# Feed-forward taps, gelu and product: one instruction for two tiles instead of one for each

**Profile.** The page is one execution under the profiler, slowest core; times in us unless marked ns, Lnnn a source line. Parts: engine busy times, 40 slices in busy tenths (PEclk is TensorE's granted clock), DMA queues, the critical chain, the costliest instruction groups (busy, mean ns, idle before and its releaser), DMA issues.

```text
span 4449.4 us, 85161 instructions; the slowest of 8 cores (4435.1 to 4449.4 us)
## 1 busy us (share of the span) xinstructions
PE 4295.5 (97%) x28988; PEld 2568.3 (58%) x28988; DVE 2478.4 (56%) x4917; ACT 2098.0 (47%) x4254; POOL 462.0 (10%) x875
## 2 busy tenths in 40 slices
PE   6889999998999999999999999999999999999988
PEld 3456556564555555555555555555655665555655
DVE  4556555465466556545655655655654575565554
ACT  3644544454464454445444444544644455354353
POOL 1011011111010001010000101100010110100010
PEclk8999999999999999999999999999999999999999
DMA  9589668689766576556656647556664665665654
GB/s 182 105 144 158 108 110 137 108 136 161 142 96 100 90 149 100 85 96 100 95 91 99 98 85 157 96 92 130 116 100 85 109 107 96 100 100 94 124 100 92
DMA packets 158814, 497.50 MB, mean 112 GB/s; under 512 B 22464, under 2 KB 46976, under 8 KB 158400
## 3 DMA queue, kind: packets, MB, share of 16 engines
q0 software_dynamic: 125424, 454.22, 62.8%
q1 hardware_dynamic: 32976, 37.84, 2.9%
HBM read 928.58 MB, written 17.78 MB: 213 GB/s over the span
## 4 chain that ended last, share of the span: by engine, by line
PE 90%; DMA 3%; DVE 3%; ACT 2%; issue 2%; POOL 0%; DVEq 0%; SPq 0%; ACTq 0%; POOLq 0%
PE ps L671 27%; PE ps L495 25%; PE ps L711 14%; PE ps L804 5%; PE ps L766 5%; PE ps L786 5%; PE ps L538 2%; DMA sb_wbuf<-wl 2%; PE ps L649 1%; PE ps L487 1%; DMA sb_wbuf<-wada 1%; DVE sb_G L1235 1%; PE ps L654 1%; PE ps L552 1%; ACT sb_h L880 0%
## 5 line engine op out<-in xcount | busy, mean ns | idle before, releaser
L671 PE MATMUL ps<-sb_h,sb_wbuf 128*128 128x384 bf16 (+3 forms) x8096 | 1274.5, 319 | 29.2 <-ACT sb_h L897 11.6
L495 PE MATMUL ps<-sb_h,sb_wbuf 128*128 128x384 bf16 (+5 forms) x7872 | 1248.6, 315 | 22.4 <-ACT sb_G L1104 8.2
L671 PEld LDWEIGHTS ps<-sb_h,sb_wbuf 128*128 128x128 bf16 x8096 | 777.5, 97 | 516.4 <-issue 41.3
L495 PEld LDWEIGHTS ps<-sb_h,sb_wbuf 128*128 128x128 bf16 x7872 | 740.6, 97 | 486.5 <-issue 41.7
L1433 DVE SCALAR_TENSOR_TENSOR sb_wk<-ps,sb_sm,sb_wk 128x384 f32<-128x384 f32 (+1 forms) x1012 | 602.7, 596 | 512.5 <-ACT sb_wk L1066 457.9
L1558 POOL DMA_DIRECT2D sb_wbuf<-wl x816 | 432.6, 532 | 3756.4 <-PE ps L671 991.4
L711 PE MATMUL ps<-sb_G,sb_wbuf 128*128 128x384 bf16 (+2 forms) x4048 | 673.6, 321 | 8.1 <-DVE sb_x L1449 4.5
L1066 ACT ACTIVATE sb_wk<-ps,sb_sm 128x384 f32<-128x384 f32 (+1 forms) x506 | 286.2, 567 | 680.8 <-PE ps L671 661.4
L711 PEld LDWEIGHTS ps<-sb_G,sb_wbuf 128*128 128x128 bf16 x4048 | 378.6, 98 | 282.3 <-issue 71.8
L1104 ACT ACTIVATE sb_G<-ps 128x384 bf16<-128x384 f32 (+2 forms) x576 | 253.6, 463 | 485.9 <-PE ps L495 458.1
L1012 ACT ACTIVATE sb_h<-ps 128x512 bf16<-128x512 f32 (+1 forms) x410 | 220.4, 590 | 289.7 <-PE ps L614 126.8
(11 more groups left out here) (139 smaller groups left out, 3209.0 us busy)
## 6 DMA issues: line engine op xcount, KB each, us to landing
sb_wbuf<-wl POOLq DMA_DIRECT2D x816, 512.0 KB, 6.5
sb_wbuf<-wada POOLq DMA_DIRECT2D x48, 512.0 KB, 9.7
sb_x<-xTp SPq DMA_DIRECT2D x22, 768.0 KB, 21.7
yT<-sb_x SPq DMA_DIRECT2D x20, 768.0 KB, 12.1
sb_x<-xTp SPq DMA_DIRECT2D x2, 512.0 KB, 17.5
yT<-sb_x SPq DMA_DIRECT2D x2, 512.0 KB, 3.4
sb_eb<-eb POOLq DMA_DIRECT2D x1, 768.0 KB, 26.7
sb_sm<-smalls SPq DMA_DIRECT2D x2, 344.0 KB, 13.0
```

Of the source, the lines that this page charges most:

```text
L495: ins = pe.e.matmul(ps[:, 0:hi - lo], lhsT=wv(w)[:, k, c0:c0 + 128], rhs=HB[i % 2][:, k, 2 + lo:2 + hi], start=k == 0, stop=k == KT - 1)
L671: ins = pe.e.matmul(ps[:, 0:hi - lo], lhsT=wv(w)[:, k, c0:c0 + 128], rhs=HB[i % 2][:, k, 2 + lo:2 + hi], start=k == 0, stop=k == KT - 1)
```

**Timings so far.**

- median of 3 runs: 4457.15 us (4454.70 to 4463.34)
- the profiled execution: its time, its span: 4451.4 us, 4449.4 us
- spans of the 8 cores: 4435.1 to 4449.4 us
- granted TensorE clock, as a share: 0.988 to 0.990
- TensorE matmul busy: 4295.5 us, 97%
- VectorE busy: 2478.4 us, 56%
- ScalarE busy: 2098.0 us, 47%
- GpSimd busy: 462.0 us, 10%
- chain that ended last: TensorE 90%, DMA 3%, VectorE 3%, ScalarE 2%
- up projection matmuls (L671): 8096, 1274.5 us busy, 29.2 us idle before them
- taps 1 and 2 (L1433): 1012, 602.7 us busy
- tap 0 (L1066) / gelu (L1038) / product (L1419): 506 each, 286.2 / 299.3 / 265.9 us busy

**Task.**

```python
D_MODEL = 1024; D_FF = 2816; CONV_W = 3
def conv_ffn(h, conv_prefix, ffn_w_up, ffn_conv_w, ffn_conv_b, ffn_w_down):
    T = h.shape[1]
    up = jnp.einsum('btd,df->btf', h, ffn_w_up)
    a, b = jnp.split(up, 2, axis=-1)
    a_ext = jnp.concatenate([conv_prefix.astype(a.dtype), a], axis=1)
    conv = sum(a_ext[:, j:j + T] * ffn_conv_w[j] for j in range(CONV_W)) + ffn_conv_b
    out = jnp.einsum('btf,fd->btd', jax.nn.gelu(conv) * b, ffn_w_down)
    return out, a_ext[:, -(CONV_W - 1):]
```

**Change tried.** In the units whose stretch is 1 to 4 (units 1, 3, 4, 5, 6, 7, 8 and 10) both tiles of an f are handled together: one ScalarE tap, two VectorE taps, one gelu and one product, each over 128 x 2 x 384. The four work tiles become one tensor, so that a pair of them is one operand, and a pair of neighbouring PSUM banks is read as one operand. The ScalarE tap waits for both a tiles; the product of f - 1 is issued behind the taps of f. So that a pair always begins on an even bank, the bank counter of TensorE is made even behind each place where a modulation group may stand; this is done in all units.

```diff
@@ -79,6 +79,11 @@
 
 def tiles_of(u):
     return [Tile(u[0], u[1], j) for j in range(2)]
+
+
+def is_wide(u):
+
+    return 1 <= u[1] <= 4
 
 
 def attn_blocks(u):
@@ -205,7 +210,8 @@
     cst_s = sb("csts", [128, FT, 2], F32)
     rowst = sb("rowst", [128, 416], F32)
     nrm = [sb("nrm%d" % i, [128, TW], F32) for i in range(3)]
-    wk = [sb("wk%d" % i, [128, SCW], F32) for i in range(4)]
+    wkall = sb("wk", [128, 4, SCW], F32)
+    wk = [wkall[:, i, :] for i in range(4)]
     wks = sb("wks", [128, 36], F32)
     wbuf = [sb("wbuf%d" % i, [128, 2048], BF16) for i in range(NBUF)]
     sm = [sb("sm%d" % l, [128, NS], F32) for l in range(2)]
@@ -240,6 +246,12 @@
 
     def gt(j, f, n):
         return G[:, (24 * j + f) * TW:(24 * j + f) * TW + n]
+
+    def gts(f):
+        return G[:].rearrange("p (j f c) -> p j f c", j=2, f=24)[:, :, f, :]
+
+    def banks2(b):
+        return ps_all[:, 512 * b:512 * b + 1024].rearrange("p (t c) -> p t c", t=2)
 
     def mp(j, dt, n):
         o = (24 * j + 8 + 2 * dt) * TW
@@ -688,6 +700,7 @@
                 if last:
                     w_done(ws[f], pe_full, key)
                     mods("U", i, f)
+                    cnt["ps"] += cnt["ps"] % 2
 
         def phase_d(i):
             l = UNITS[i][0]
@@ -1026,8 +1039,32 @@
                 else:
                     dens(i, a[1])
 
+        def phase_u_wide(i):
+            l, p = UNITS[i]
+
+            def gelu(f):
+                acc = wkall[:, 2 * (f % 2):2 * (f % 2) + 2, 0:TW]
+                act.wait_ge(*v_cv.at((i, f, 1)))
+                act.e.activation(out=acc, in_=acc, func=AF.Gelu_apprx_tanh,
+                                 bias=sm[l][:, S_CB + f:S_CB + f + 1]).then_inc(*a_gelu.inc((i, f, 1)))
+
+            for f in range(FT):
+                for j in range(2):
+                    act.wait_ge(*pe_full.at(("fa", i, f, j)))
+                if f >= 2:
+                    act.wait_ge(*v_f.at((i, f - 2, 1)))
+                act.wait_ge(*v_sgu.at((i + 1, 3, 1)))
+                act.e.activation(out=wkall[:, 2 * (f % 2):2 * (f % 2) + 2, 0:TW], in_=banks2(bank_of[("fa", i, f, 0)])[:, :, 0:TW],
+                                 func=AF.Copy, scale=sm[l][:, S_CW + 3 * f:S_CW + 3 * f + 1]).then_inc(*a_tap.inc((i, f, 1)))
+                if f:
+                    gelu(f - 1)
+            gelu(FT - 1)
+
         def phase_u(i):
             l, p = UNITS[i]
+            if is_wide(UNITS[i]):
+                phase_u_wide(i)
+                return
             order = u_order(i)
 
             def gelu(n):
@@ -1404,8 +1441,41 @@
                 else:
                     mults(i, a[1], a[2])
 
+        def phase_u_wide(i):
+            l, p = UNITS[i]
+
+            def mult(f):
+                acc = wkall[:, 2 * (f % 2):2 * (f % 2) + 2, 0:TW]
+                dve.wait_ge(*a_gelu.at((i, f, 1)))
+                for j in range(2):
+                    dve.wait_ge(*pe_full.at(("fb", i, f, j)))
+                if f == 0 and i in (8, 10):
+                    dve.wait_ge(*d_row.at(("P", i + 1)))
+                dve.e.tensor_tensor(out=gts(f), in0=acc, in1=banks2(bank_of[("fb", i, f, 0)])[:, :, 0:TW],
+                                    op=ALU.mult).then_inc(*v_f.inc((i, f, 1)))
+                v_f.value[(i, f, 0)] = v_f.value[(i, f, 1)]
+
+            for f in range(FT):
+                ps = banks2(bank_of[("fa", i, f, 0)])
+                acc = wkall[:, 2 * (f % 2):2 * (f % 2) + 2, 0:TW]
+                dve.wait_ge(*a_tap.at((i, f, 1)))
+                for j in range(1, 3):
+                    if j == 2:
+                        dve.wait_ge(*v_cv.at((i, f, 1, 1)))
+                    cw = sm[l][:, S_CW + 3 * f + j:S_CW + 3 * f + j + 1]
+                    dve.e.scalar_tensor_tensor(out=acc, in0=ps[:, :, j:j + TW], scalar=cw, in1=acc, op0=ALU.mult,
+                                               op1=ALU.add).then_inc(*v_cv.inc((i, f, 1, 1) if j == 1 else (i, f, 1)))
+                v_cv.value[(i, f, 0)] = v_cv.value[(i, f, 1)]
+                if f:
+                    mult(f - 1)
+                mods("U", i, f)
+            mult(FT - 1)
+
         def phase_u(i):
             l, p = UNITS[i]
+            if is_wide(UNITS[i]):
+                phase_u_wide(i)
+                return
             order = u_order(i)
 
             def mult(n):
```

**After the run.** Slower: a run takes 0.96% more time than it did.

The changed kernel is slower: by the ratio of the runs, 1.0096 (95% interval 1.0082 to 1.0110), which on 4457.35 us is 4500 us. (The plain median of its six runs, 4628.63 us, is not that time, as in three of them the cores of one die ran at a granted clock of 0.85 to 0.93; the other three took 4496.4 to 4499.2 us.) The profiled execution took 4498.0 us, its span is 4496.2 us.

A forecast was written before the change was run, and what follows sets the result against it. TensorE was taken to set the pace, with the change altering when PSUM banks come free. Losses of 34 us (unit 1), 5.5 us (first scores) and 1 to 2 us (unit 0) summed to 41: 4498 us, likely 4482 to 4512.

The forecast's parts named there:

- TensorE sets the pace, so fewer instructions elsewhere buy nothing: Unit 1's feed-forward: TensorE takes 5.22 us per f, 5.61 with a modulation group; fewer ScalarE and VectorE instructions buy it nothing.
- Cost of the wide instructions, from narrow ones of two widths: VectorE at 1.04 ns a column: wide tap near 1.02 us, wide product near 0.94; ScalarE's wide tap about 0.98.
- The chain through an f: Unit 1, from an f's start: ScalarE tap 2.93 to 3.91, VectorE taps 4.02 to 6.15, previous product done near 7.05 us.
- Without modulation groups no stall in the loop: A bank returns after eight tiles; the product, done near 7.05 us, is needed at 7.83: 0.8 us of slack.
- Unit 1 loses 34 us in ten pairs of f: Unit 1's feed-forward: two f take 14.2 us instead of 10.83, so 3.4 us for each of ten pairs, 34 us.
- The first attention scores of the next unit wait 0.8 us for a wide product in each of seven wide units, 5.5 us: Behind six down projection matmuls, the scores need bank 2 at 1.1 us; it is free at 1.85: 5.5 us in all.
- Unit 0, which only skips banks, loses 1 to 2 us: Unit 0 also skips banks; its second tile may wait some tenths, 1 to 2 us in all.
- The three terms: Unit 1's feed-forward 34 us, first attention scores in seven wide units 5.5 us, unit 0 1 to 2 us; sum 41.

**Why the prediction was right.**

The change makes VectorE and ScalarE do the convolution taps, gelu and product of two tiles in one instruction each. It was forecast at 4498 us against 4457; it measured 1.0096 times the kernel before, 4500 us. **The main cause is one stage: unit 1's up projection went from 119.5 to 154.7 us, because the wide product hands back its PSUM bank only 6.93 us into the next feature block f, and the modulation groups of that unit, each of which now spends two banks, make TensorE ask for that bank at about 5.2 to 5.6 us.**

- *TensorE sets the pace, so fewer instructions elsewhere buy nothing.* Right. VectorE's busy time fell by 75 us and ScalarE's by 80 us; the units that have wide instructions and no modulation groups took 114.7 us for their up projection before and after.
- *Cost of the wide instructions, from narrow ones of two widths.* A VectorE tap was put at 1.02 us (1.017 measured), a product at 0.94 (0.944), ScalarE's tap at 0.98 (0.900). The first two came from the slope between 192 and 384 columns, 1.04 ns a column. The Trainium skill ("VectorE: DVE Perf Modes", section "The TRN2 errata — SBUF-src ops pay a fixed extra latency per instruction") has (N + 151)/0.96 ns for a float32 tensor_tensor add of N columns; that is an estimate of 957 ns for 768 columns and 557 for 384. The traces, with a product that has one operand in PSUM, have 944 and 544: the same slope, and 13 ns less at both widths. ScalarE's tap was put 0.08 us too long, with no second width behind it; the trace before had one, 0.422 us for 192 columns and 0.583 for 384, from which 0.90 follows.
- *The chain through an f.* The product was put at 7.05 us after the start of the f, and TensorE's period, the time from one f to the next, at about 7.1. Measured: 6.93 and 7.08. That the period came out closer than the product is luck in part: the product was 0.12 us earlier than forecast, and TensorE started 0.15 us after it ended, where the forecast left 0.05 or less.
- *Without modulation groups no stall in the loop.* Right: with the groups written into spare columns of a bank that was in use anyway, all instructions still wide and the product still ending 6.92 us after the start, unit 1 took 119.49 us.
- *Unit 1 loses 34 us in ten pairs of f.* It lost 35.2: twenty waits for the wide product, 30.4 us, and one more of 1.7 in front of a modulation group. The waits fall short of the loss as the last matmul before each is counted as busy until it has drained: the 32 matmuls of an f are shown as 5.37 us before a wait where they take 5.22 without one, and a pair of f went from 10.83 to 14.16 us, 3.33 more, of which its two waits are 3.03.
- *The first attention scores of the next unit wait 0.8 us for a wide product in each of seven wide units, 5.5 us.* Right, with seven waits of 0.73 us, 5.1 in all; the down projections of units 3 to 7 grew from 74.95 to 75.74 us.
- *Unit 0, which only skips banks, loses 1 to 2 us.* Right. Its up projection, with six waits for narrow products, 2.0 us in all on core 0, took 96.9 to 98.0 us on the eight cores where it had taken 93.8 to 95.7. The down projection gave part of that back, and up and down together grew from 158.1 to 159.8 us in the mean, by 1.7. One core alone can mislead here: the profiled core of the kernel before took 160.0 us, with a granted clock of 0.97 in that unit, while the other seven took 156.9 to 158.2. With the bank skip and nothing wide they took 159.3 to 159.8 us on the four cores that were granted 0.99 of the clock or more there; with everything wide and no bank skipped 157.6 in the mean. In the time of the whole kernel so small a loss doesn't show: with the bank skip alone it took 1.0001 times the time before (0.9988 to 1.0014).

The three terms sum to 35.2 + 5.1 + 1.7 = 42.0 us, where the forecast had 41 and the ratio of the runs gives 43. The mean span of the eight cores grew by more, 49.0 us (4443.1 to 4492.1). Of that, 3.0 us lie ahead of unit 0's up projection (332.7 us before, 335.7 after), where the three other kernels with wide instructions took 332.8 to 333.4 us, so that they don't belong to the change. The remaining 4 us lie in small pieces between and in other stages, and their cause stays open.

Each half of the cause of the main loss was also taken out alone. With the bank skip alone and nothing wide: 119.57 us for unit 1's up projection. With the wide instructions and no bank spent by the groups: 119.49. With unit 1 narrow, the bank skip kept and the other seven units wide: 119.56, and the kernel some 4462 us. With wide instructions and skipped banks, but gelu and product of the block before issued ahead of the taps: 119.49 us, waits at the scores gone, ratio 0.9990 (0.9962 to 1.0018) to the kernel before. So neither the width of the operands nor the skipped bank makes that stage slow; the late return and the shorter ring together do. That last kernel gains nothing measurable either, as TensorE bounds it.

**What to carry to other kernels.**

Merging instructions on an engine with time to spare can make a result later, and what pays is the resource that the result hands back. Count, bank by bank, when the ring asks for it again, and do that for each stage with an odd member in the ring: the ring here was just long enough in the plain stages and failed in the one that spends extra banks behind wide instructions. When a period is longer than the busy time of every engine in it, look for a hand-back that stands behind other work in program order; moving it ahead cost nothing here and gave the 43 us back, as far as it can be measured.

**What the runs showed of the hardware.**

One VectorE or ScalarE instruction over a pair of neighbouring PSUM banks cost what its columns say: 1.017 us for 768 columns of a tap against 0.617 for 384, 0.944 against 0.544 for a product, and 0.900 against 0.583 for ScalarE's tap. In the kernels in which TensorE did not stall the three wide ones took nearly the same, 1.017 to 1.018, 0.942 to 0.954 and 0.901 to 0.902 us. And the granted clock of TensorE in the changed kernel's windows from 680 to 820 us was 1.00, although in unit 1 it stood idle for 1.3 to 1.7 us in each 7.08 us.
